# Expert stage of a two-layer mixture-of-experts kernel: a new row order for the gate and up weights, and the activations handled in two halves

**Trace summary.** How to read it: one execution, slowest core, us unless ns; L and a number is a source line. 1 busy time by engine, 2 the same in 40 slices (tenths; PEclk the granted TensorE clock), 3 DMA queues, 4 the chain that set the end, 5 groups by cost and what they waited for, 6 DMA issues and landing times.

```text
span 2582.7 us, 37092 instructions
## 1 busy us (share of the span) xinstructions
PE 2260.6 (88%) x13176; PEld 1823.2 (71%) x13176; DVE 1693.7 (66%) x2344; ACT 1350.4 (52%) x1779; POOL 500.5 (19%) x494
## 2 busy tenths in 40 slices
PE   3899998999499999999963999999959999999994
PEld 2888996764377777777753889977547777777773
DVE  2423225663588888888868424267468888888886
ACT  2221215621177777777753222264137777777773
POOL 2210005330112121212115200042012122121210
PEclk7999999999699999999986999999969999999997
DMA  7355212220699999999943562222279999999983
GB/s 278 125 198 200 90 42 81 84 74 33 219 330 344 339 337 330 340 334 340 337 150 125 180 208 74 75 91 89 74 287 324 330 334 336 325 332 325 338 312 120
DMA packets 228812, 573.50 MB, mean 222 GB/s; under 512 B 23408, under 2 KB 24432, under 8 KB 222064
## 3 DMA queue, kind: packets, MB, share of 16 engines
q1 hardware_dynamic: 209136, 551.18, 60.6%
q0 software_dynamic: 19584, 21.03, 2.3%
HBM read 576.32 MB, written 44.56 MB: 240 GB/s over the span
## 4 chain that ended last, share of the span: by engine, by line
PE 72%; DVE 16%; issue 3%; DMA 3%; ACT 2%; POOL 2%; POOLq 1%; SPq 0%; DVEq 0%; ACTq 0%
PE PS L1091 34%; PE PS L899 19%; DVE w_lo L1842 5%; PE PS L1020 4%; PE PS L1001 3%; DVE x_lo L1842 3%; DVE arena L1868 2%; PE PS L835 2%; PE PS L1117 2%; PE PS L988 2%; PE PS L930 2%; ACT a_hi L1356 2%; PE PS L945 1%; PE PS L962 1%; DVE arena L1542 1%
## 5 line engine op out<-in xcount | busy, mean ns | idle before, releaser
L1842 DVE TENSOR_TENSOR w_lo<-arena,w_hi 128x1024 fp32r<-128x1024 f32 x768 | 916.4, 1220 | 80.1 <-ACT w_hi L1341 69.6
L1341 ACT ACTIVATE w_hi<-arena 128x1024 fp32r<-128x1024 f32 x768 | 806.9, 1060 | 206.2 <-PE PS L1091 205.4
L899 PE MATMUL PS<-wc_hi,h_hi 128*128 128x256 f32 x1408 | 411.0, 292 | 27.7 <-DVE h_lo L1550 22.6
L899 PE MATMUL PS<-wc_hi,h_lo 128*128 128x256 f32 x1408 | 402.3, 286 | 0.0
L899 PE MATMUL PS<-wc_lo,h_hi 128*128 128x256 f32 x1408 | 402.2, 286 | 0.0
L1091 PE MATMUL PS<-w_hi,x_hi 128*128 128x512 f32 x1024 | 317.6, 391 | 4.3 <-ACT w_hi L1341 4.3
L899 PEld LDWEIGHTS PS<-wc_hi,h_hi 128*128 128x128 f32 x1408 | 274.0, 195 | 62.6 <-issue 62.6
L1091 PE MATMUL PS<-w_lo,x_hi 128*128 128x512 f32 x1024 | 316.6, 390 | 0.0
L1091 PE MATMUL PS<-w_hi,x_lo 128*128 128x512 f32 x1024 | 316.4, 390 | 0.0
L899 PEld LDWEIGHTS PS<-wc_hi,h_lo 128*128 128x128 f32 x1408 | 274.5, 195 | 0.0
L899 PEld LDWEIGHTS PS<-wc_lo,h_hi 128*128 128x128 f32 x1408 | 274.0, 195 | 0.0
(11 more groups left out here) (175 smaller groups left out, 2940.8 us busy)
## 6 DMA issues: line engine op xcount, KB each, us to landing
arena<-in_exp_w_gate SPq DMA_DIRECT2D x64, 2048.0 KB, 10.0
arena<-in_exp_w_up SPq DMA_DIRECT2D x64, 2048.0 KB, 10.9
arena<-in_exp_w_down SPq DMA_DIRECT2D x64, 2048.0 KB, 8.0
arena<-in_w_in SPq DMA_DIRECT2D x64, 512.0 KB, 3.3
arena<-in_ada_w SPq DMA_DIRECT2D x20, 1024.0 KB, 4.9
bc<-in_ada_w SPq DMA_DIRECT2D x20, 1024.0 KB, 4.9
arena<-y_d SPq DMA_DIRECT2D x20, 512.0 KB, 8.5
arena<-in_ada_w SPq DMA_DIRECT2D x4, 2048.0 KB, 14.6
```

The lines of the kernel that those rows point to most:

```text
L899: mm = pe.matmul(bank[:, tile * HC:(tile + 1) * HC], x[:, kk, t * P:(t + 1) * P], y[w % 3][:, k, :], start=(kk == 0 and i == 0 and tile == 0),
L1341: act_e.activation(w_hi[u % 3][:, :, :], raw(s, u), ACT.Copy).then_inc(S(l, "whi_ready"), 1)
L1842: dve.tensor_tensor(dst, src, hi.bitcast(F32), ALU.subtract).then_inc(S(l, ready), 1)
```

**Timings so far.**

| what | value |
|---|---|
| median of 3 runs | 2585.3 us (2581.49 to 2587.98) |
| the profiled execution: its time, its span | 2584.58 us, 2582.7 us |
| PE, DVE, ACT busy | 88%, 66%, 52% of the span |
| DVE `w_lo` (L1842) | 768 instructions, 916.4 us, mean 1220 ns |
| ACT `w_hi` (L1341) | 768 instructions, 806.9 us, mean 1060 ns |
| PE in the chain of work that ended last, L1091 alone | 34% of the span |
| loads of gate, up, down, 2048 KB each | 10.0, 10.9, 8.0 us from issue to landing |

**Task.**

```python
def run(args):
    tok_b, e_b = args
    xb = h_pad[tok_b]                                   # 128 tokens x 1024
    return (jax.nn.silu(xb @ w_gate[e_b]) * (xb @ w_up[e_b])) @ w_down[e_b]
                                                        # 1024x512, 1024x512, 512x1024
y = lax.map(run, (buf_tok.reshape(nb, MOE_BLOCK), blk_exp)).reshape(P, D)
out = jnp.zeros((T + 1, D), h.dtype).at[buf_tok].add(y * buf_w[:, None].astype(y.dtype))
```

**Change tried.** Gate and up weights are read with rows 8p to 8p+7 on partition p, which is one run of 16 KB, where before partition p held rows p, 128+p, 256+p and so on in eight runs of 2 KB. So that the contraction matches, the tokens are turned from columns taken 8 apart. The activations are multiplied, turned, rounded and subtracted in two halves of 256 columns, the second half in PSUM bank 7. DVE's subtraction for unit 8 moves ahead of the multiplication by up, and ACT's rounding of the activations moves ahead of that of the next tokens. The down weights keep their order of rows.

```diff
-                    sp.dma_start(wg[s], A["exp_w_gate"][l, e].rearrange("(k p) n -> p k n", p=P))\
+                    sp.dma_start(wg[s], A["exp_w_gate"][l, e].rearrange("(p k) n -> p k n", p=P))\
...
-                    sp.dma_start(wu[s], A["exp_w_up"][l, e].rearrange("(k p) n -> p k n", p=P))\
+                    sp.dma_start(wu[s], A["exp_w_up"][l, e].rearrange("(p k) n -> p k n", p=P))\
...
-                        c = (half * 4 + i) * P
-                        mm = pe.transpose(PS[half][:, i * P:(i + 1) * P], xg[s][:, c:c + P], ident[:, :])
+                        mm = pe.transpose(PS[half][:, i * P:(i + 1) * P], xg[s][:, half * 4 + i:D:KD], ident[:, :])
...
-                        if u == 8 and i == 2:
-                            pe.wait_ge(S(l, "alo_ready"), b + 1)
+                        if u in (8, 10) and i == 2:
+                            pe.wait_ge(S(l, "alo_ready"), 2 * b + (u - 6) // 2)
...
-                        pe.wait_ge(S(l, "a_ready"), b + 1)
-                        for f in range(4):
-                            mm = pe.transpose(PS[4][:, f * P:(f + 1) * P], act[:, f * P:(f + 1) * P], ident[:, :])
-                        mm.then_inc(S(l, "at_done"), 1)
+                        for half in range(2):
+                            pe.wait_ge(S(l, "a_ready"), 2 * b + half + 1)
+                            for f in range(2 * half, 2 * half + 2):
+                                mm = pe.transpose(PS[4 + 3 * half][:, f % 2 * P:(f % 2 + 1) * P],
+                                                  act[:, f * P:(f + 1) * P], ident[:, :])
+                            mm.then_inc(S(l, "at_done"), 1)
                         turn_x(o, 1).then_inc(S(l, f"xg_used{o}"), 1)
-                        pe.wait_ge(S(l, "ahi_ready"), b + 1)
 
                         pe.wait_ge(S(l, "y_copied"), 2 * b + 2)
                         for f in range(4):
+                            if f % 2 == 0:
+                                pe.wait_ge(S(l, "ahi_ready"), 2 * b + f // 2 + 1)
                             unit(b, 8 + f, [a_hi[:, f, :]] * 2, [a_lo[:, f, :]] * 2, [PS[5], PS[6]], f == 0, f == 3)
...
                         for u in range(7, 10):
                             high(u)
+                        for half in range(2):
+                            act_e.wait_ge(S(l, "at_done"), 2 * b + half + 1)
+                            act_e.activation(a_hi[:, 2 * half:2 * half + 2, :],
+                                             PS[4 + 3 * half][:, 0:2 * P]
+                                             .rearrange("p (a b) -> p a b", a=2), ACT.Copy)\
+                                .then_inc(S(l, "ahi_ready"), 1)
                         act_e.wait_ge(S(l, "xt_done"), b + 2)
                         evac_x(0)
-                        act_e.wait_ge(S(l, "at_done"), b + 1)
-                        act_e.activation(a_hi[:, :, :], PS[4][:, :].rearrange("p (a b) -> p a b", a=4), ACT.Copy)\
-                            .then_inc(S(l, "ahi_ready"), 1)
...
+                        low_w(8)
                         dve.wait_ge(S(l, "gate_step"), b + 1)
 
                         dve.wait_ge(S(l, "w_used"), b * UNITS + 8 + 3)
-                        dve.scalar_tensor_tensor(act, act, 0.5, PS[3][:, :], ALU.mult, ALU.mult)\
-                            .then_inc(S(l, "a_ready"), 1)
-                        low_w(8)
-                        dve.wait_ge(S(l, "ahi_ready"), b + 1)
-                        low(a_lo[:, :, :], PS[4][:, :].rearrange("p (a b) -> p a b", a=4), a_hi[:, :, :], "alo_ready")
+                        for half in range(2):
+                            o = slice(2 * half * P, (2 * half + 2) * P)
+                            dve.scalar_tensor_tensor(act[:, o], act[:, o], 0.5, PS[3][:, o], ALU.mult, ALU.mult)\
+                                .then_inc(S(l, "a_ready"), 1)
+                        for half in range(2):
+                            o = slice(2 * half, 2 * half + 2)
+                            dve.wait_ge(S(l, "ahi_ready"), 2 * b + half + 1)
+                            low(a_lo[:, o, :], PS[4 + 3 * half][:, 0:2 * P]
+                                .rearrange("p (a b) -> p a b", a=2), a_hi[:, o, :], "alo_ready")
                         low_w(9)
-                        dve.wait_ge(S(l, "xhi_ready"), 2 * b + 3)
-                        low_x(0)
-                        dve.wait_ge(S(l, "xhi_ready"), 2 * b + 4)
-                        low_x(1)
+                        for half in range(2):
+                            dve.wait_ge(S(l, "xhi_ready"), 2 * b + 3 + half)
+                            low_x(half)
                         low_w(10)
                         low_w(11)
```

More of the change, by code:

```diff
@@ L284, in build @@
         x_in0, x_in1, x_in2 = sem("x_in0"), sem("x_in1"), sem("x_in2")
-        pool_passed = sem("pool_passed")
+        passed = sem("passed")
         out_done = sem("out_done")
@@ L644, in _ @@
                         e = sp.value_load(ints[0:1, bass.ds(2 * i + 2 + s, 1)], min_val=0, max_val=NE - 1)
[L646 to L651, removed]
+                        b = 2 * i + s
+                        for last, load in ((4, expert_gate), (8, expert_up), (12, expert_down)):
+                            sp.wait_ge(S(l, "wlo_ready"), b * UNITS + last)
+                            load(s, e)
                 sp.wait_ge(S(l, "y_out"), 32 * n_pairs + 16)
@@ L770, in gather @@
                     pool.wait_ge(S(l, f"idx_cp{s}"), cp_count)
-                    pool.sem_inc(pool_passed, 1)
+                    pool.sem_inc(passed, 1)
                     pool.indirect_dma_start(xg[s], None, h_d, bass.IndirectOffsetOnAxis(ap=idx_slot[s][:, :], axis=0),
```

**Effect.** Change in run time: -1.6%.

| kernel | median, us | ratio to before, 95% interval |
|---|---|---|
| before | 2586.64 (2581.49 to 2588.16, 4 runs) | |
| after | 2545.02 (2544.33 to 2547.32, 4 runs) | 0.9844 [0.9827, 0.9861] |

The kernel is 41.6 us faster. The forecast was 2555 us, in a range of 2538 to 2578.

What follows compares the result with a forecast made beforehand. DVE's chain to w_lo of unit 10 was taken to bound each expert block: about 0.5 us less, 19.8 to 19.3 us, over 64 blocks 32 us, taken as 30, giving 2555 us, range 2538 to 2578.

Steps and rivals of the forecast that it cites:

- DVE's list decides, not the start of the first down unit: Expert stage: DVE's chain to w_lo of unit 10 sets the block; starting unit 8 earlier only lengthens PE's wait there.
- what PE lacks goes in two waits of each block: Expert stage, 64 blocks: PE waits before unit 8 for rounded activations, and in unit 10 0.62 us for w_lo.
- the subtraction fits in DVE's idle 1.10 us, but delays the multiplication by 0.12 us: DVE before the multiplication by up: unit 8's 1.22 us subtraction moves into the 1.10 us hole, delaying the multiplication about 0.12 us.
- the first rounded half arrives 1.55 us after the last up product: DVE's list after the multiplication: two halves of 0.37 us, then a wait until about 915.8 for the first rounded half.
- 3.15 us from the rests of the activations to the third down unit's subtraction: DVE's list: 0.75 us of a_lo, 1.2 for unit 9, 1.2 for tokens; unit 10's subtraction starts near 918.95, not 919.46.
- PE's wait in the third down unit grows: Unit 10: unit 8 starts some 0.55 us earlier while a block shortens about 0.5 us, so PE waits longer.
- the weights don't bind: Expert stage loads: DMA share 0.95 of a 19.8 us block is 18.8 us, below 19.3; longer runs should lower it.
- a slower turn of the tokens from strided columns: Turn's weight loads, four taking 0.59 us: at three times, block 0.3 us longer, kernel about 2604 us; chance of slower 0.09.

**Why the prediction was right, and where its sum was off.**

**The main cause.** The kernel became 41.6 us faster because DVE can begin the rests of the activations (the value minus its rounded part) 0.70 us earlier in each of the 64 blocks of the expert stage (1.57 instead of 2.27 us after the last up product), and therefore releases PE in the third down unit 0.64 us earlier. A block went from 19.80 to 19.14 us. Two edits were needed. With the activations in halves alone, and ACT's rounding moved forward with them, the kernel took 2576.84 us beside 2587.86 of the kernel before, with DVE's subtraction for the first down unit moved forward alone 2585.82 us (no difference that can be measured), and with both 2547.92 us: 11, 2 and 40 us. Together they give three times the sum of the two. Halves make the data arrive sooner, the move makes DVE free when it arrives. That ACT's new order, which went with the halves, has a share of its own was not tested.

**The step "DVE's list decides, not the start of the first down unit" held.** With halves alone PE started that unit as early as with the whole change (1.78 against 1.77 us after the last up product), and gained 0.24 us a block instead of 0.66.

**The step "what PE lacks goes in two waits of each block" left out a third.** Beside the waits for the rounded activations (20.9 us over all blocks) and for the split of the third down unit (40.0 us), PE waited 21.9 us for the multiplication by up, before it could turn the activations. That wait all but went (about 5 us left, by 0.08 us in a block), the first went wholly, and the second fell to 37.1 us. The forecast went by DVE's chain and so lost nothing by it, but of the roughly 41 us of idle time that PE lost, about 17 lay there.

**The step "the subtraction fits in DVE's idle 1.10 us, but delays the multiplication by 0.12 us" was mis-sized.** It delays it by nothing: the multiplication starts 0.20 us after the last up product both before and after. The sum added the 1.22 us of the subtraction to the end of the instruction ahead. In the trace of the kernel after, the subtraction starts at 906.19, while the instruction ahead, started at 905.59, is shown for 0.68 us: 0.08 us of overlap, and again 0.03 us before the multiplication. The Trainium skill, page "VectorE: DVE Perf Modes", section "The DRAIN you can't avoid", says that a next operation which is not held back starts earlier than the drain (the emptying of the pipeline behind the operation ahead) would let it; the trace agrees, with neighbours 0.03 to 0.09 us into each other.

**The step "the first rounded half arrives 1.55 us after the last up product" came out at 1.57 us, by luck.** The forecast had the multiplication start at 0.32 us, which left 1.23 us for half of the multiplication, the turn and the rounding. It starts at 0.20 us, and these three take 1.37 us (0.48, 0.47 and 0.42 us from one start to the next, 2.07 us for the whole pieces before). A start 0.12 us too late and a way 0.14 us too short cancel.

**The step "3.15 us from the rests of the activations to the third down unit's subtraction" was mis-sized in the same way.** It was 0.75 + 1.2 + 1.2 us; measured, from one start to the next, are 0.67 + 1.13 + 1.20 = 3.00 us. As the arrival before it was hit, this 0.15 us is nearly all of the miss between the forecast gain of 0.5 us a block and the measured 0.66. Over 64 blocks 0.16 us is 10 us, the distance from 2555 to 2545.

**The step "PE's wait in the third down unit grows" was wrong.** It went from 0.62 to 0.57 us, since DVE's gain (0.64 us) came out slightly above that of PE's early start (0.60 us) where 0.5 and 0.55 had been forecast.

**The step "the weights don't bind" held.** With the new row order alone (16 KB runs) the kernel took 2586.06 us, and without it but with all the rest 2547.92 us. The forecast 18.8 us of DMA work in a block sufficed for the 19.14 us that it became: the DMA share was 0.96 to 0.99 with 2 KB runs, 0.90 to 0.95 with 16 KB, and in neither did an engine wait for the weights in the steady part. The few microseconds that the runs were to bring at the start of a stage are not shown: row order alone gave a ratio of 0.9991 [0.9982, 1.0001], and on top of all the rest it gave 2.9 us, with runs of the two kernels that touch.

**The rival, a slower turn of the tokens from strided columns, was real and too small.** A weight load from columns 8 apart takes 188 ns instead of 140, 1.34 times and not the doubling that the rival needed, and four of them together 0.64 instead of 0.59 us. The Trainium skill, page "SBUF — State Buffer", section "Door 1: The DMA port swizzle", says that reads which leave a 16-byte line at each element pay a penalty, so that float32 can be strided for free by at most 4; the trace agrees in direction at a stride of 8, and the runs show that it stayed off the path.

**What to carry to other kernels.**

Where a chain crosses two engines and comes back, as DVE to PE to ACT to DVE here, ask two things at the return: when the data arrives, and whether the engine that takes it is free then. Here either alone paid 11 us or nothing that could be measured, and both together 40 us, so edits that each measure little or nothing may have to be tried together. An earlier start of the busiest engine is not a gain until the next wait behind it has been followed. And before a layout is credited with a gain, run it alone: here it made the transfers cheaper and the kernel no faster.

**What the runs showed of the hardware.**

Runs of 16 KB instead of 2 KB for two thirds of the weights, with everything else as before, lowered the DMA share from 0.95 to 0.89 from 1000 to 1100 us with the rate unchanged at 335 and 334 GB/s, and the median landing of a gate load in the first expert stage from 10.1 to 8.2 us: the same bytes occupy the engines about 6% less, though the kernel has no use for it. With 2 KB runs and all the rest of the change the kernel ran at a share of 0.96 to 0.99 without one wait for a weight load in the steady part: a DMA share near 1 alone does not say that the loads set the time. That fits with how early they are issued. A gate load goes out at 904.85 us and lands in 10.6 us (median), and by the two sets of raw weights the rounding that first reads it comes about 30 us after the issue (an estimate: the same rounding one block earlier starts near 916, and a block is 19.14 us).

DVE's neighbouring float32 instructions are shown 0.03 to 0.09 us into each other in the kernel after, so a list of them is shorter than the sum of the durations shown. A weight load of 128 x 128 float32 took 188 ns from columns 8 apart and 140 ns from adjacent ones.
